# Key compression of a hybrid decoder step: steps moved ahead of and into the projection, copies shared by three engines, stores moved behind page loads

## The chip, the cores and the metric

One Trainium2 chip, one of its cores. The metric is device microseconds of one execution of the whole program; the kernel before has a median of 736.03 us over three runs (735.76 to 736.95).

## What is computed

One inference step of a one-layer decoder for 512 prompt tokens and 8 x 8 sample tokens. Cut to what matters here:

```
p = rmsnorm(x) @ w_in                     # 1024 x 1816: q, kv_cmp, kv_slc, kv_win, gates, u
full_cmp = concat(cache_cmp_kv[page_table], kv_cmp)        # 8 x 16 pages of 128 rows, k and v
blk = full_cmp in blocks of 64 rows + cmp_pos_emb
kc = rmsnorm(einsum('bnlkd,lde->bnke', blk_keys, w_cmp_k))  # key compression
vc = einsum('bnlkd,lde->bnke', blk_values, w_cmp_v)         # value compression
attention over kc/vc, over the 16 best blocks, over a window; gates; pooling mixer on u
h = x + concat(A, P) @ w_out;   y = h + mixture of 16 experts (rmsnorm(h))
```

## The kernel before, in words

Each engine has a program written out by hand, with semaphores between them. TensorE runs, in this order: the input projection as 4 column quarters c times 5 row tiles i (tiles 0 to 3 of 128 prompt rows, tile 4 of the 64 sample rows); the first steps of the key compression; four stages g of the pooling mixer, each with some compression steps inside; five "turns" i, in which q and k of a tile are transposed, each with some compression steps; a small product that spreads the gates (line 1014); then attention of the prompt in NP = 32 units u, of which the scores run AHEAD = 3 units ahead. After that come the sample attention (from L1166), the output projection (L1321) and the experts (L1420).

A compression step (r, d), with r = 0 for keys and 1 for values and d = 0 to 63, is four small matmuls (`compress`, L958). It multiplies the slice w_cmp[r][:, d, :] with a chunk: column d of every head of all cached rows, copied together (128 x 268 values) by another engine into a ring of RING = 13 chunks. Chunk d can be written only after step d - 13 has read its place (`chunk_free`, semaphore chunk_used). All 64 key chunks are copied by GpSimd (`regroup`, L2465): 13 before it normalises the keys of the selected and window branches (L2495, L2498), the rest behind. The value chunks are shared: even ones by GpSimd, d % 4 == 1 by VectorE (L2078), d % 4 == 3 by ScalarE (L1641). Value compression is done in units u = 12 to 19, eight steps in each, and a helper engine copies the chunks of unit u + 1 at the end of its own work for unit u.

The 64 key steps stand so: 13 behind the projection (AT_HEAD), 6 in each mixer stage (AT_MIX), 3 in each turn (AT_TURN), and 12 (`compress_fill`) as three groups of 4 behind the scores of units 0, 1 and 2.

VectorE, behind the gate product, takes for each unit and each of two key heads the scores out of a PSUM bank with a running extreme (`logits_of`, L2018), for three units ahead; between them it copies the sample queries (L1891). The scores of a unit use banks 0 and 1, one for each head, and each half of the array rows serves one head. Then, in program order, `raw(0)` takes the compressed keys from PSUM (L1849, L1852), squares them (L2052), and only then comes the logits_of of unit 3. TensorE's product over those squares (L1023) stands behind the transposes of unit 0.

The cached values overwrite the cached keys in the same memory, so the page loads of the values wait for the last key chunk (`regrouped_at(0, HD - 1)`), on SyncE (b = 2, 4, 6, 0; L733) and on GpSimd (b = 3, 5, 7, 1; L2445). SyncE's queue also loads w_cmp_k (L738; behind heads_ms, since it overwrites the squares of q), and between the mixer and the value pages it issues the stores of the new pool rows and of the new k/v rows (L762, 24 stores).

```
store(kvp("new_cmp_kv_prompt"), proj[:, 0:4, CCMP:CCMP + 256])
...
sp.wait_ge(regrouped, regrouped_at(0, HD - 1))
for b in (2, 4):
    load_cmp(b, 1)
```

Of the kernel before, what the change touches and what calls it, by code (L numbers as in the profile page):

```python
# [16 lines left out]
NS = DB * DS  # L17
# [37 lines left out]
AT_HEAD, AT_MIX, AT_TURN = 13, 6, 3  # L55
DONE = AT_HEAD + 4 * AT_MIX + TILES * AT_TURN
# [78 lines left out]

def compress_head():

    return [(0, d) for d in range(AT_HEAD)]


def compress_mix(g):

    return [(0, d) for d in range(AT_HEAD + AT_MIX * g, AT_HEAD + AT_MIX * (g + 1))]


def compress_turn(i):

    return [(0, d) for d in range(DONE - AT_TURN * (TILES - i), DONE - AT_TURN * (TILES - i - 1))]


def compress_fill():

    return [(0, d) for d in range(DONE, HD)]

# [13 lines left out]
def psum_plan():  # L168
# [16 lines left out]
    for c in range(1, 4):  # L185
        for i in range(TILES):
            add(("in", c, i))
    for par in range(2):
        add(("cmp", 0, par), bank=6 + par)
# [93 lines left out]
def hybrid_step(nc, a, out, scratch):  # L283

    with ExitStack() as ctx:
# [121 lines left out]

        def chunk_free(eng, r, d):

            n = r * (HD - 1) + d - RING  # L410
            if d < RING:
                if r:
                    for par in range(2):
                        filled(eng, ("cmp", 0, par))
            else:
                eng.wait_ge(chunk_used, n + 1)

        def by_pool(r, d):

            return r == 0 or d % 2 == 0  # L420

        def regrouped_at(r, d):

            return d + 3 if r == 0 else HD + 3 + d // 2 + 1
# [254 lines left out]
        def _(sp):  # L679
# [92 lines left out]
            store(kvp("new_cmp_kv_prompt"), proj[:, 0:4, CCMP:CCMP + 256])  # L772
            store(kvs("new_cmp_kv_sample"), proj[0:NS, 4, CCMP:CCMP + 256])
            store(out["new_pool_sample"][:, 0:7, :], a["state_pool"][:, 8:15, :])
            sp.wait_ge(k_ready, 4 * TILES)
            store(kvp("new_slc_kv_prompt"), proj[:, 0:4, CSLC:CSLC + 256])
            store(kvs("new_slc_kv_sample"), proj[0:NS, 4, CSLC:CSLC + 256])
            store(kvp("new_win_kv_prompt"), proj[:, 0:4, CWIN:CWIN + 256])
            for b in range(DB):
                store(out["new_win_kv_sample"][b, 504:512].rearrange("q c h d -> q (c h d)"), proj[8 * b:8 * b + 8, 4, CWIN:CWIN + 256])  # L780
# [9 lines left out]
            load_cmp(0, 1)  # L790

# [17 lines left out]
            sp.wait_ge(by_vector, HD // 4)  # L809
            sp.wait_ge(by_scalar, HD // 4)  # L810
# [93 lines left out]
        def _(pe):  # L904
# [12 lines left out]

            xT(0)
            for c in range(4):
                for i in range(TILES):  # L920
                    n = ROWS[i]
                    if c == 0:
                        for half in range(2):
                            taken(pe, ("xT", i, half))
# [19 lines left out]

            def compress(r, d):

                if d == 0:
                    pe.wait_ge(ld_wcmp, 32 * (r + 1))
                    for par in range(2):
                        opened(pe, ("cmp", r, par))  # L950
                if by_pool(r, d):
                    pe.wait_ge(regrouped, regrouped_at(r, d))
                else:
                    pe.wait_ge((by_vector, by_scalar)[d % 4 // 2], d // 4 + 1)
                for par in range(2):
                    rows = slice(64 * par, 64 * par + 64)
                    for g in range(2):
                        last = pe.matmul(ps(("cmp", r, par))[64 * g:64 * g + 64, 0:2 * SIDE], w_cmp[r][rows, d, :],  # L958
                                         chunks[r][d % RING][rows, g, :], start=d == 0, stop=d == HD - 1)
                    if d == HD - 1:  # L960
                        written(last, ("cmp", r, par))
                if d < HD - 1:
                    last.then_inc(chunk_used, 1)
# [164 lines left out]
            for u in range(AHEAD):  # L1128
                p_scores(u)
                for r, d in share(compress_fill(), AHEAD, u):  # L1130
                    compress(r, d)
# [385 lines left out]
        def _(sc):  # L1517
# [18 lines left out]
            for c in range(4):  # L1536
                for i in range(TILES):
                    n = ROWS[i]
                    if (c * TILES + i) % 2 == 0:
                        filled(sc, ("in", c, i))  # L1540
                        for q in range(2 if i == 4 else 0):
                            r = slice(NS * q, NS * q + NS)
                            last = sc.activation(proj[0:NS, 4, c * WC + q * WH:c * WC + (q + 1) * WH], ps(("in", c, 4))[r, 0:WH], ACT.Copy,
                                                 scale=rstd[r, 0, 4:5])
                        if i < 4:
                            last = sc.activation(proj[0:n, i, c * WC:(c + 1) * WC], ps(("in", c, i))[0:n, 0:WC], ACT.Copy,
                                                 scale=rstd[0:n, 0, i:i + 1])
                        read(last, ("in", c, i))
                if c == 2:
# [213 lines left out]
        def _(ve):  # L1763
# [29 lines left out]
            for c in range(4):  # L1793
                for i in range(TILES):
# [3 lines left out]
                    if (c * TILES + i) % 2 == 1:  # L1798
# [8 lines left out]
                        read(last, ("in", c, i))  # L1807
                if c == 2:
# [606 lines left out]
        def _(po):  # L2415
# [83 lines left out]
            for d in range(RING, HD):  # L2499
                regroup(0, d)  # L2500
# [202 lines left out]
```

## Time and profile before

| what | value |
|---|---|
| median of 3 runs | 736.03 us |
| the profiled execution's own time | 733.98 us |
| its span | 732.0 us (1.98 us lie around it) |
| TensorE busy | 701.5 us, 96% of the span |
| VectorE, ScalarE, GpSimd busy | 267.0, 170.6, 236.9 us |
| TensorE's mean granted clock | 0.993 |
| TensorE's work of the projection ends | 124.8 us |
| key compression ends on TensorE | about 164 us |
| value compression on TensorE | 208.5 to 239.3 us |
| experts begin | 447.9 us |

How to read it: times are us from the span's start. PE is TensorE, DVE VectorE, ACT ScalarE, POOL GpSimd, SP (SPq) SyncE's DMA queue. "[2.15 <-POOL xh L2465]" behind an instruction says that its engine sat idle for 2.15 us just before it and what ended that. Matmuls overlap, so rows of PE start before the row above has ended.

### The profile page before, as it was taken

How to read it: one execution, taken by the hardware profiler on the slowest of the kernel's cores; microseconds unless marked ns; L12 is line 12 of the kernel's file. 1: busy time of each engine (PE TensorE's matmuls, PEld its weight loads, DVE VectorE, ACT ScalarE, POOL GpSimd, SP SyncE). 2: the span in 40 equal slices, each digit the busy share in tenths (PEclk: the TensorE clock that was granted, in tenths of full speed). 3: DMA queues.
4: the chain of work that ended last, by engine and by line, in shares of the span. 5: the costliest groups of instructions: out<-in, count | busy, mean ns of one | idle time of the engine just before them, and what ended most of it. 6: DMA issues, size and time to landing. Idle time of an engine off the chain costs nothing.

```text
span 732.0 us, 16640 instructions
## 1 busy us (share of the span) xinstructions
PE 701.5 (96%) x6596; PEld 397.6 (54%) x6596; DVE 267.0 (36%) x720; ACT 170.6 (23%) x365; POOL 236.9 (32%) x393
## 2 busy tenths in 40 slices
PE   6999999998989889998999989999999999999998
PEld 3555455874766556877455553455544555444542
DVE  1200044048668868875133283111001111011157
ACT  3200030237556554443100111010001000010100
POOL 2456256898585766861000001000000000000050
PEclk9999999999999899999999999999999999999999
DMA  9958614068910998988991183899999999999784
GB/s 281 270 172 250 196 35 89 2 185 225 240 57 4 247 315 270 304 261 215 388 381 49 64 324 102 328 326 380 407 420 420 416 422 419 427 416 422 329 279 139
DMA packets 86067, 191.79 MB, mean 262 GB/s; under 512 B 15702, under 2 KB 59110, under 8 KB 81501
## 3 DMA queue, kind: packets, MB, share of 16 engines
q1 hardware_dynamic: 70549, 150.62, 57.9%
q0 software_dynamic: 12160, 31.97, 13.8%
q10 hardware_dynamic: 3280, 8.13, 2.8%
q8 instruction: 53, 0.87, 0.5%
q14 instruction: 25, 0.20, 0.1%
HBM read 174.09 MB, written 16.70 MB: 261 GB/s over the span
## 4 chain that ended last, share of the span: by engine, by line
PE 53%; DMA 6%; DVE 4%; SPq 2%; issue 2%; ACT 1%; POOL 0%; DVEq 0%; ACTq 0%; POOLq 0%
PE bank L1420 29%; PE bank L1321 8%; DMA arena<-in_w_down 3%; SPq L797 2%; PE bank L1263 2%; PE bank L1404 1%; PE bank L1512 1%; DMA xh<-in_state_win_kv 1%; PE bank L1350 1%; PE bank L1312 1%; PE bank L1341 1%; PE bank L1141 1%; PE bank L1111 1%; DMA arena<-expert_rows,row_i 1%; PE bank L1166 1%
## 5 line engine op out<-in xcount | busy, mean ns | idle before, releaser
L1420 PE MATMUL bank<-arena,proj 128*32 128x256 f32 (+1 forms) x2352 | 237.0, 479 | 1.8 <-DVE proj L2340 0.8
L1420 PEld LDWEIGHTS bank<-arena,proj 128*32 128x32 f32 x2352 | 103.3, 110 | 95.2 <-issue 76.8
L2535 POOL DMA_INDIRECT proj<-normed_rows,idx x12 | 11.5, 954 | 299.3 <-PE bank L1404 190.7
L941 PE MATMUL bank<-arena,amT 128*128 128x454 f32 x256 | 101.1, 553 | 0.8 <-DVE amT L1782 0.8
L2350 DVE TENSOR_TENSOR proj<-proj,bank 128x256 f32<-128x256 f32 x24 | 10.0, 420 | 208.7 <-PE bank L1420 208.6
L2445 POOL DMA_DIRECT2D arena<-in_cache_cmp_kv x128 | 68.6, 536 | 51.9 <-issue 44.2
L941 PEld LDWEIGHTS bank<-arena,amT 128*128 128x128 f32 x256 | 48.6, 192 | 49.3 <-issue 48.0
L2452 POOL DMA_DIRECT2D arena<-in_cache_slc_kv x96 | 56.9, 595 | 18.3 <-PE bank L958 6.3
L1420 PE MATMUL bank<-amT,proj 128*32 128x512 f32 (+1 forms) x336 | 56.5, 532 | 0.0
L1420 PE MATMUL bank<-queries_and_bias,proj 128*32 128x512 f32 (+1 forms) x384 | 56.5, 486 | 0.0
L2465 POOL COPY arena<-arena 128x268 f32<-128x268 f32 x64 | 37.9, 657 | 23.9 <-PE bank L938 16.5
L1588 ACT ACTIVATE arena<-arena,st 128x512 f32<-128x512 f32 (+3 forms) x48 | 26.6, 555 | 35.1 <-DVE st L2018 35.0
L1733 ACT ACTIVATE proj<-bank 128x512 f32<-128x512 f32 x24 | 14.3, 598 | 82.6 <-PE bank L1420 82.6
L1420 PEld LDWEIGHTS bank<-queries_and_bias,proj 128*32 128x32 f32 x384 | 21.4, 110 | 17.3 <-issue 13.7
L1420 PEld LDWEIGHTS bank<-amT,proj 128*32 128x32 f32 x336 | 19.4, 110 | 19.1 <-issue 17.4
L1719 ACT ACTIVATE proj<-bank 128x512 f32<-128x512 f32 x12 | 7.2, 597 | 96.8 <-PE bank L1404 96.8
L1321 PE MATMUL bank<-arena,amT 128*128 128x512 f32 x64 | 29.0, 595 | 0.0
L2546 POOL DMA_INDIRECT arena<-expert_rows,row_i x8 | 7.9, 990 | 57.5 <-DMA expert_rows<-proj 55.3
L2018 DVE CUSTOM_DVE_ANT_0 arena<-bank,queries_and_bias 128x512 f32<-128x512 f32 (+3 forms) x48 | 21.8, 488 | 12.9 <-PE bank L1098 11.9
L1726 ACT ACTIVATE proj<-bank 128x512 f32<-128x512 f32 x12 | 7.2, 598 | 77.4 <-PE bank L1420 77.4
L1141 PE MATMUL bank<-mats,arena 128*128 128x128 f32 x120 | 19.6, 296 | 4.5 <-ACT proj L1603 4.3
L2465 POOL COPY xh<-arena 128x268 f32<-128x268 f32 x32 | 22.5, 753 | 3.8 <-PE bank L958 3.8
(382 smaller groups left out, 1017.3 us busy)
## 6 DMA issues: line engine op xcount, KB each, us to landing
arena<-in_w_up SPq DMA_DIRECT2D x13, 2048.0 KB, 19.0
arena<-in_w_down SPq DMA_DIRECT2D x13, 2048.0 KB, 19.2
arena<-in_w_gate SPq DMA_DIRECT2D x10, 2048.0 KB, 18.4
arena<-in_cache_cmp_kv POOLq DMA_DIRECT2D x128, 64.0 KB, 2.5
arena<-in_cache_cmp_kv SPq DMA_DIRECT2D x128, 64.0 KB, 2.2
amT<-in_w_gate SPq DMA_DIRECT2D x3, 2048.0 KB, 15.6
queries_and_bias<-in_w_gate SPq DMA_DIRECT2D x3, 2048.0 KB, 14.1
expert_rows<-proj ACTq DMA_DIRECT2D x11, 512.0 KB, 9.7
```

What stands on the lines that cost most here:

```text
L797: sp.dma_start(pages[b % 4][:, first:first + count, k, :], src)\
L941: last = pe.matmul(ps(("in", c, i))[0:n, 0:WC], xnT[:, k, i * P:i * P + n], w_in[c % 2][:, k, :], start=k == 0, stop=k == KC - 1)
L1141: last = pe.transpose(ps(("p_T", u, k))[:, c * P:(c + 1) * P], pS[u % 4][:, k, c * P:(c + 1) * P], ident)
L1263: pe.matmul(ps(name)[64 * s:64 * s + 64, 0:P], PT[:, k // 4, c0:c0 + 64], value_pages(2 * t + s, k // HALF_PAGES, k % HALF_PAGES), start=k ...
L1321: last = pe.matmul(ps(("h", i, half))[0:n, :], amT[:, k, i * P:i * P + n], out_matrix(k, half), start=k == 0, stop=k == KC - 1)
L1420: ins = pe.matmul(dst[part, :], rows[:, part], own if q < TRIO else shared, start=start, stop=stop)
L1588: sc.activation(z, z, ACT.Exp, bias=st[:, m:m + 1], scale=-1.0, accum_out=st[:, d:d + 1]).then_inc(p_e, 1)
L1733: sc.activation(ytok[:, half * 512:(half + 1) * 512], BY[half][:, :], ACT.Copy).then_inc(y_taken, 1)
L2018: read(ve.tensor_tensor_reduce(pS[u % 4][:, k, 0:n], ps(("p_s", u, k))[:, 0:n], dist[:, SEQ - n:SEQ], -SLOPES[g + G * k], 3e38, ALU.add, A ...
L2445: po.dma_start(sides[:, b // 4, b % 4 * PAGES + k, :], src).then_inc(ld_last, 16)
L2452: po.dma_start(pages[b % 4][:, first:first + count, k, :], src)\
L2465: po.tensor_copy(chunk_out(r, d), chunk_in(d)).then_inc(regrouped, 1)
```

## The change

- The constants AT_HEAD, AT_TURN and DONE go; AT_MIX becomes 8.
- Steps d = 0 to 12 run inside the projection, between row tiles 2 and 3 of the last column quarter (`compress_amid`); steps 13 to 25 run behind the projection, 26 to 57 in the mixer stages, eight in each, and 58 to 63 are shared over the five turns. The twelve steps between the scores of units 0 to 2 are gone from there.
- Chunks 13 to 19 are copied by VectorE and 20 to 25 by ScalarE, each behind row tile 2 of the last quarter in its own program. GpSimd copies 0 to 12 and 26 to 63.
- The two PSUM banks of the key compression (6 and 7) are planned ahead of the last two tiles of the projection.
- On SyncE 14 stores (new_cmp_kv, new_slc_kv, new_win_kv) move from ahead of the value page loads to behind them. The nine stores of new pool rows and the copy of state_pool stay.

```diff
-AT_HEAD, AT_MIX, AT_TURN = 13, 6, 3
-DONE = AT_HEAD + 4 * AT_MIX + TILES * AT_TURN
+AT_MIX = 8
+MIXED = 2 * RING + 4 * AT_MIX
+KEYS_BY_VECTOR, KEYS_BY_SCALAR = range(RING, RING + 7), range(RING + 7, 2 * RING)
...
+def compress_amid():
+
+    return [(0, d) for d in range(RING)]
...
 def compress_head():
-    return [(0, d) for d in range(AT_HEAD)]
+    return [(0, d) for d in range(RING, 2 * RING)]
...
 def compress_turn(i):
-    return [(0, d) for d in range(DONE - AT_TURN * (TILES - i), DONE - AT_TURN * (TILES - i - 1))]
-def compress_fill():
-    return [(0, d) for d in range(DONE, HD)]
+    return share([(0, d) for d in range(MIXED, HD)], TILES, i)
...
+        def keys_ready(eng):
+            eng.wait_ge(regrouped, regrouped_at(0, 0) - 1)
+            eng.wait_ge(ld_cache, 64 * 16)
+            eng.wait_ge(ld_last, 64 * 16)
...
         def regrouped_at(r, d):
-            return d + 3 if r == 0 else HD + 3 + d // 2 + 1
+            if r == 0:
+                return d + 3 - (0 if d < RING else RING)
+            return HD + 3 - RING + d // 2 + 1
...
             for c in range(4):
                 for i in range(TILES):
                     n = ROWS[i]
+                    if c == 3 and i == 3:
+                        for r, d in compress_amid():
+                            compress(r, d)
...
             for u in range(AHEAD):
                 p_scores(u)
-                for r, d in share(compress_fill(), AHEAD, u):
-                    compress(r, d)
...
+                    if c == 3 and i == 2:
+                        keys_ready(sc)
+                        for d in KEYS_BY_SCALAR:
+                            chunk_free(sc, 0, d)
+                            sc.activation(chunk_out(0, d), chunk_in(d), ACT.Copy).then_inc(by_scalar, 1)
...
+                    if c == 3 and i == 2:
+                        keys_ready(ve)
+                        for d in KEYS_BY_VECTOR:
+                            chunk_free(ve, 0, d)
+                            ve.tensor_copy(chunk_out(0, d), chunk_in(d)).then_inc(by_vector, 1)
...
-            for d in range(RING, HD):
+            for d in range(2 * RING, HD):
                 regroup(0, d)
```

On SyncE the two lines for new_cmp_kv, the wait for k_ready and the twelve stores of new_slc_kv and new_win_kv stand behind `load_cmp(0, 1)` instead of ahead of the wait for the last key chunk.

## Rows read from the trace of the kernel before

**Rows 1.** The page: busy time of each engine.
```profile
PE 701.5 (96%) x6596; PEld 397.6 (54%) x6596; DVE 267.0 (36%) x720; ACT 170.6 (23%) x365; POOL 236.9 (32%) x393
```
**Rows 2.** PE's waits up to 330 us: total, times, longest.
```profile
PE bank L1141 <- ACT proj L1603: 4.3, 9, 0.6
```
**Rows 3.** Timeline of PE, last quarter to mixer: start, us, line, form, count.
```profile
96.99 24.67 PE L941 MATMUL bank<-arena,amT 128*128 128x454 f32 x64
...
124.81 3.20 PE L958 MATMUL bank<-arena,xh 64*64 64x134 f32 x104
...
130.42 1.60 PE L958 MATMUL bank<-arena,xh 64*64 64x134 f32 x48
...
135.52 1.60 PE L958 MATMUL bank<-arena,xh 64*64 64x134 f32 x48
```
**Rows 4.** Timeline of PE, units 0 to 4 of the prompt's scores.
```profile
159.32 1.67 PE L1098 MATMUL bank<-kTs,queries_and_bias 64*128 64x512 f32 x4
...
167.66 0.71 PE L1023 MATMUL bank<-xh,mats 128*128 128x264 f32 x2 [1.00 <-DVE xh L2052]
```
**Rows 5.** Timeline of DVE in the same stretch.
```profile
158.50 0.69 DVE L2018 CUSTOM_DVE_ANT_0 arena<-bank,queries_and_bias 128x512 f32<-128x512 f32 x1 [0.52 <-PE bank L1098]
...
160.47 0.69 DVE L2018 CUSTOM_DVE_ANT_0 arena<-bank,queries_and_bias 128x512 f32<-128x512 f32 x1 [0.43 <-PE bank L1098]
...
163.15 0.69 DVE L2018 CUSTOM_DVE_ANT_0 arena<-bank,queries_and_bias 128x512 f32<-128x512 f32 x1 [0.99 <-PE bank L1098]
...
167.17 0.43 DVE L2052 TENSOR_TENSOR xh<-xh 128x264 f32<-128x264 f32 x1
```
**Rows 6.** Windows: busy time, PEclk, DMA share, GB/s; landing of w_cmp_k.
```profile
116.00:116.50 0.50, 0.50 (x2) 0.19 (x1) 0.47 (x2) 0.00 (x0) 0.40 (x1) 1.00 1.78 360
116.50:117.00 0.50, 0.50 (x3) 0.26 (x2) 0.50 (x2) 0.00 (x0) 0.42 (x2) 1.00 0.00 0
```
**Rows 7.** Timeline of POOL: key chunks, and the value pages' end.
```profile
146.27 11.85 POOL L2465 COPY arena<-arena 128x268 f32<-128x268 f32 x20 [1.52 <-PE bank L958]
...
206.86 0.62 POOL L2470 COPY arena<-proj 128x512 f32<-128x512 f32 x1 [1.67 <-DMA arena<-in_cache_cmp_kv]
```
**Rows 8.** Timeline of SP's queue.
```profile
145.87 0.35 SPq L759 DMA_DIRECT2D queries_and_bias<-in_c_dist  x1
...
150.91 0.87 SPq L762 DMA_DIRECT2D out_new_pool_sample<-in_state_pool  x1
...
158.79 17.88 SPq L733 DMA_DIRECT2D arena<-in_cache_cmp_kv  x32
```
**Rows 9.** Timeline of PE, units 11 to 13: the first value steps.
```profile
201.97 1.51 PE L1111 MATMUL bank<-proj 128*64 128x256 f32 x12
...
205.78 0.58 PE L1141 MATMUL bank<-mats,arena 128*128 128x128 f32 x2 [0.65 <-ACT proj L1603]
208.51 3.56 PE L958 MATMUL bank<-xh,arena 64*64 64x134 f32 x64 [2.15 <-POOL xh L2465]
212.00 2.09 PE L1111 MATMUL bank<-proj 128*64 128x256 f32 x12
...
214.81 2.06 PE L958 MATMUL bank<-xh,arena 64*64 64x134 f32 x64
```
**Rows 10.** Timeline of DVE: the first value chunks.
```profile
207.56 1.86 DVE L2078 COPY xh<-arena 128x268 f32<-128x268 f32 x2 [1.60 <-POOL arena L2470]
...
221.51 0.83 DVE L2078 COPY xh<-arena 128x268 f32<-128x268 f32 x2
```
**Rows 11.** Windows: the two stretches in which PE's granted clock was low.
```profile
210.00:212.00 2.00, 2.00 (x33) 1.65 (x33) 1.85 (x3) 2.00 (x7) 2.00 (x3) 0.50 0.00 0
...
246.00:248.00 2.00, 2.00 (x9) 1.35 (x10) 1.88 (x10) 0.85 (x2) 2.00 (x4) 0.50 1.06 317
```
**Rows 12.** Timeline of PE ahead of and in the second stretch.
```profile
242.53 1.17 PE L1098 MATMUL bank<-kTs,queries_and_bias 64*128 64x256 f32 x4 [0.98 <-DVE st L2018]
244.34 1.52 PE L1141 MATMUL bank<-mats,arena 128*128 128x128 f32 x6 [0.63 <-ACT proj L1603]
```

More of the change, by code:

```diff
@@ L133, in share @@
     return items[len(items) * k // n:len(items) * (k + 1) // n]
+def compress_amid():
+    return [(0, d) for d in range(RING)]
 def compress_head():
-    return [(0, d) for d in range(AT_HEAD)]
+    return [(0, d) for d in range(RING, 2 * RING)]
 def compress_mix(g):
-    return [(0, d) for d in range(AT_HEAD + AT_MIX * g, AT_HEAD + AT_MIX * (g + 1))]
+    return [(0, d) for d in range(2 * RING + AT_MIX * g, 2 * RING + AT_MIX * (g + 1))]
 def compress_turn(i):
-    return [(0, d) for d in range(DONE - AT_TURN * (TILES - i), DONE - AT_TURN * (TILES - i - 1))]
-def compress_fill():
-    return [(0, d) for d in range(DONE, HD)]
+    return share([(0, d) for d in range(MIXED, HD)], TILES, i)
 def compress_steps(u):
@@ L186, in psum_plan @@
         for i in range(TILES):
-            add(("in", c, i))
-    for par in range(2):
-        add(("cmp", 0, par), bank=6 + par)
+            if c == 3 and i == 3:
+                for par in range(2):
+                    add(("cmp", 0, par), bank=6 + par)
+            add(("in", c, i), pool=8 if c < 3 else 6)
     nxt[0] = 0
@@ L416, in chunk_free, with maker, made_at @@
                 eng.wait_ge(chunk_used, n + 1)
-        def by_pool(r, d):
-            return r == 0 or d % 2 == 0
+        def maker(r, d):
+            if r == 0:
+                return by_vector if d in KEYS_BY_VECTOR else by_scalar if d in KEYS_BY_SCALAR else regrouped
+            return (regrouped, by_vector, regrouped, by_scalar)[d % 4]
         def regrouped_at(r, d):
-            return d + 3 if r == 0 else HD + 3 + d // 2 + 1
+            if r == 0:
+                return d + 3 - (0 if d < RING else RING)
+            return HD + 3 - RING + d // 2 + 1
+        def made_at(r, d):
+            signal = maker(r, d)
+            if signal is regrouped:
+                return regrouped_at(r, d)
+            keys = KEYS_BY_VECTOR if signal is by_vector else KEYS_BY_SCALAR
+            return d - keys[0] + 1 if r == 0 else len(keys) + d // 4 + 1
         SLC = 2 * 4096
@@ L771, in _ @@
                 store(out["new_pool_sample"][b, 7:15, :], proj[8 * b:8 * b + 8, 4, CU:CU + 512], st_pool)
-            store(kvp("new_cmp_kv_prompt"), proj[:, 0:4, CCMP:CCMP + 256])
-            store(kvs("new_cmp_kv_sample"), proj[0:NS, 4, CCMP:CCMP + 256])
             store(out["new_pool_sample"][:, 0:7, :], a["state_pool"][:, 8:15, :])
[L775 to L780, printed above, removed]
             sp.wait_ge(regrouped, regrouped_at(0, HD - 1))
@@ L790, in _ @@
             load_cmp(0, 1)
+            store(kvp("new_cmp_kv_prompt"), proj[:, 0:4, CCMP:CCMP + 256])
+            store(kvs("new_cmp_kv_sample"), proj[0:NS, 4, CCMP:CCMP + 256])
+            sp.wait_ge(k_ready, 4 * TILES)
+            store(kvp("new_slc_kv_prompt"), proj[:, 0:4, CSLC:CSLC + 256])
+            store(kvs("new_slc_kv_sample"), proj[0:NS, 4, CSLC:CSLC + 256])
+            store(kvp("new_win_kv_prompt"), proj[:, 0:4, CWIN:CWIN + 256])
+            for b in range(DB):
+                store(out["new_win_kv_sample"][b, 504:512].rearrange("q c h d -> q (c h d)"), proj[8 * b:8 * b + 8, 4, CWIN:CWIN + 256])
             def load_slc(b, first, count):
@@ L808, in _ @@
             sp.wait_ge(regrouped, regrouped_at(1, HD - 2))
-            sp.wait_ge(by_vector, HD // 4)
-            sp.wait_ge(by_scalar, HD // 4)
+            sp.wait_ge(by_vector, made_at(1, HD - 3))
+            sp.wait_ge(by_scalar, made_at(1, HD - 1))
             load_slc(0, 0, 2)
@@ L916, in xT, with compress @@
                     written(last, ("xT", i, half))
+            def compress(r, d):
+                if d == 0:
+                    pe.wait_ge(ld_wcmp, 32 * (r + 1))
+                    for par in range(2):
+                        opened(pe, ("cmp", r, par))
+                pe.wait_ge(maker(r, d), made_at(r, d))
+                for par in range(2):
+                    rows = slice(64 * par, 64 * par + 64)
+                    for g in range(2):
+                        last = pe.matmul(ps(("cmp", r, par))[64 * g:64 * g + 64, 0:2 * SIDE], w_cmp[r][rows, d, :],
+                                         chunks[r][d % RING][rows, g, :], start=d == 0, stop=d == HD - 1)
+                    if d == HD - 1:
+                        written(last, ("cmp", r, par))
+                if d < HD - 1:
+                    last.then_inc(chunk_used, 1)
             xT(0)
@@ L921, in _ @@
                     n = ROWS[i]
+                    if c == 3 and i == 3:
+                        for r, d in compress_amid():
+                            compress(r, d)
                     if c == 0:
@@ L943, in _ @@
                     written(last, ("in", c, i))
[L945 to L963, printed above, removed]
             for r, d in compress_head():
```

## The prediction

> **What bounds the kernel now.** I read the page first: TensorE is busy for 701.5 us, 96% of the span [rows 1], so a step moved along its program costs or gains nothing by itself. What can change is its idle time and its clock. Its list of waits up to 330 us is short, and the largest entry there is spread over nine places [rows 2]. The timeline shows the one place that this change aims at: TensorE reaches the first value steps at 208.51 - 2.15 = 206.36 us and waits 2.15 us for GpSimd's chunk. The eight steps then take 3.56 us where the next eight take 2.06, and the product behind them takes 2.09 us where the same product took 1.51 earlier [rows 9]. In the windows view the granted clock is 0.50 there, 1.2 of 2.4 GHz [rows 11]. GpSimd's own wait shows why it is late: the last value page lands at 206.86 [rows 7]. The pages start at 158.79 [rows 8], just behind the last key chunk (146.27 + 11.85 = 158.12) [rows 7]. So ideally that place would shrink from 5.64 us (206.36 to 212.00) to 2.06, and 0.58 would come back in the product: 4.2 us in all. The question is what the change pays before it gets there.
>
> **Part by part, against the profiled execution.** Its own time is 733.98 us (span 732.0), 2.05 below the median; I take the difference over to the median.
>
> *Steps moved forward.* A step costs 3.20 / 13 = 0.25 us of TensorE [rows 3]. Before the gate product now stand all 64 steps instead of 52, so that point comes 12 x 0.25 = 3.0 us later. Nothing is added in total; the 3.0 us are taken from the stretch with the scores of units 0 to 2.
>
> *The wait for w_cmp_k, new.* Row tile 2 of the last quarter ends at 96.99 + 3/4 x 24.67 = 115.5 [rows 3]. Bytes of w_cmp_k still move between 116.0 and 116.5 and none after [rows 6]; nothing else is being loaded, and nothing in the change makes that load earlier. So TensorE stands from 115.5 to about 116.6: 1.1 us (0.5 if the last piece lands at the beginning of that window, 1.5 with a slow completion). All behind it moves: the gate product is 4.1 us late.
>
> *The copies moved to VectorE and ScalarE.* VectorE is free for chunks at about 118, seven copies of 0.83 to 0.93 us [rows 10] end by 124.6; ScalarE's six end earlier. TensorE needs them from 129 on. They cost nothing; the cover is the two row tiles of 6.2 and 3.3 us behind them. GpSimd restarts with chunk 26 when step 13 has run, near 129.5, at 11.85 / 20 = 0.59 us a chunk [rows 7]. A mixer stage lasts 135.52 - 130.42 = 5.1 us [rows 3], with two more steps 5.6, and eats eight chunks in that time, GpSimd makes nine in that time: no wait. Its last chunk waits for step 50, in the fourth stage. The pooling products of that stage end at 145.87 now [rows 8], then at 145.87 + 3.2 (13 steps) + 1.1 (wait) + 1.5 (six more steps in three stages) = 151.7, so the last chunk is there at 152.7, 5.4 us earlier.
>
> *SyncE's queue.* From the load at 145.87 to the end of the state_pool copy it needs at most 5.9 us [rows 8], so value pages start on SyncE by 157.6 (1.2 us earlier or better), on GpSimd 5.4 us earlier. The last page then lands between 201.5 and 205.7. The 14 stores behind it meet an empty queue; nobody waits for them until the late part of w_out, far behind.
>
> *Units 0 to 2, the price.* Here VectorE sets the pace. From the extreme of unit 0 (158.50) to the end of the key squares (167.60) it needs 9.10 us, and in that only 0.43 and 0.99 us are waits [rows 5]. TensorE's 12 steps stood in its own waiting between these scores. Taken out, they speed VectorE up a little: unit u + 1 may start on a bank when VectorE has read it (0.69 us + 0.07), its scores take 1.15 us (159.32 to 160.47) [rows 4, 5], so units follow each other at 1.91 us, against 1.97 and 2.68 now. That returns 0.8 us (none and 1.4 are the bounds, no wait recovered and both). The compressed keys are ready earlier, but raw(0) keeps its place behind unit 2 in VectorE's program, so this buys nothing. The product L1023, at 167.66 now, comes 4.1 - 0.8 = 3.3 us later, and with it the scores of unit 4.
>
> *Units 3 to 11.* Same work on all engines, 3.3 us later. TensorE reaches the value steps at 209.7.
>
> *The value steps.* The pages are there, GpSimd's chunks too. But VectorE and ScalarE copy theirs at the end of their unit 11: now VectorE is free for it at 207.56 - 1.60 = 205.96 [rows 10], then at 209.3. Its chunks 1 and 5 are done at 210.1 and 211.0, steps 5 to 7 take 0.8, so the eight steps end at 211.8 against 212.00. The product behind runs at full clock: 0.58 less.
>
> Sum: 209.7 is 3.3 late; the place takes 2.1 instead of 5.64 (-3.5); the product -0.6: **-0.8 us**. All behind is tied to TensorE's pace (page loads behind the last value chunk, expert matrices behind products), so it moves as a whole. 736.03 - 0.8 = 735.2.
>
> **Rivals.**
> *Faster.* The scores stretch hides the removed steps: if VectorE has more slack than I read, TensorE gets the 3.0 us back there and reaches the value steps 1.1 us late, at 207.5. VectorE's copies start at 207.1, the steps end at 209.7, 2.3 early, with 0.6 from the clock -2.9: 733.1. For it: TensorE's program is shorter there by 12 steps, and the wait of 1.00 before L1023 [rows 4] looks like slack. Against: that wait is on VectorE, which is busy for 7.7 of 9.1 us [rows 5]. The second stretch of low clock [rows 11] going away would be worth 3 us more at best (clock 0.993 over 732 us is 5.1 us for both).
>
> *Slower: a clock drop among the first scores.* The clock fell ahead of 246 us when TensorE had been idle for 0.98 and 0.63 us with scores of 1.17 us between [rows 12]. Afterwards the stretch of units 0 to 2 is of that kind: 0.95 idle behind unit 0, 0.2 twice, and 1.1 before L1023. If the clock falls there, scores take 2.3 instead of 1.15 us, and they are in the cycle with VectorE: 3.06 instead of 1.91 us, over two or three units +2.3 to +3.5. With the sum, +2.1: 738.1. It decides if the granted clock is 0.5 in any part of 162 to 171 us. Against: 1.00 us idle before L1023 brought no drop now [rows 4].
> The Trainium skill (TensorE: Matmul & The Clock Gate, Part 1) has the clock halved after a stretch in which TensorE stood idle throughout; by that rule none of these gaps costs anything and this rival is void, with the sum at 735.2. The trace disagrees: TensorE had worked for more than half of the last three us ahead of that drop [rows 12].
>
> *The work is not done by the end of the turns.* If GpSimd, restarted at 129.5, fell behind its 0.59 us (VectorE's copies beside it are over by then), TensorE would stand in the fourth stage, and the pages would start no earlier: shift 3.3 stays, value steps from 209.7 as above, and each us of standing is one lost: 736.5 or so. Against: 5.6 us per stage against 4.7 of copies.
>
> **How the numbers follow.** About 0.2% (1.5 us) is what a measurement of this kernel tells from no change. The sum case, within 1.5 us of before, has 0.45; its own range is 734.0 to 736.8, from the bounds of the w_cmp_k wait (-0.6, +0.4), of VectorE's recovery (-0.6, +0.8) and of its copies (0.2). Faster by more (VectorE's slack, or less low clock later) 0.28. Slower by more: the clock among the scores 0.20, GpSimd or others 0.07. The range reaches from 731.9 (faster rival with part of the second low stretch) to 738.8 (three units at half clock).
>
> **What would show it.** A PE wait on w_cmp_k near 115.5 of about 1 us; no wait on w_cmp_v's chunks by GpSimd near 210; SyncE's value pages starting at 156 to 157.6; L1023 starting near 171, still waiting for the key squares; short PE waits on VectorE's and ScalarE's chunks in the first eight value steps. L1023 at 169 or less, or a clock of 0.5 near 165, would prove the sum wrong on its main term.

## The result, and the profile after

| what | before | after |
|---|---|---|
| median of 41 runs each | 736.17 us | 739.05 us |
| ratio after / before, 95% interval | | 1.0031 [1.0016, 1.0045] |
| the profiled execution: time, span, mean granted clock | 733.98, 732.0, 0.993 | 740.47, 738.8, 0.984 |
| key compression done on TensorE | about 164 us | 165.5 us |
| first value steps: start, wait ahead, duration | 208.51, 2.15, 3.56 | 217.21, none, 2.06 |
| the scores behind the product behind them [rows 9] | 214.02 | 220.65 |

The change makes the kernel 0.31% slower, some 2.3 us. Two of the 41 runs after, 743.63 and 743.90 us, count as slow and are left out of the ratio; the medians lie 2.9 us apart. The profiled execution after lies 1.4 us above its median and the one of before 2.2 us below its own, so the two traces show a larger difference (6.8 us of span) than the medians do. The reason for that is the clock, and it is treated below.

The page after, busy time of each engine, and the granted clock in forty slices (a slice is 18.5 us; the two large dips are slices 7 and 10, 111 to 129 and 166 to 185 us; two shorter ones, at 250.8 to 254.3 and at 445.4 to 448.8 us, don't show at this grain):

```profile
PE 707.8 (96%) x6596; PEld 401.4 (54%) x6596; DVE 269.3 (36%) x727; ACT 173.4 (23%) x371; POOL 229.6 (31%) x380
...
PEclk9999998997999999999999999999999999999999
```

TensorE is 6.3 us busier than before [rows 1] with the same 6,596 matmuls: they ran more slowly. Its timeline after, from the last quarter of the projection to the first value steps:

```profile
97.02 18.57 PE L982 MATMUL bank<-arena,amT 128*128 128x454 f32 x48
118.62 6.08 PE L949 MATMUL bank<-arena,xh 64*64 64x134 f32 x104 [3.03 <-DMA xh<-in_w_cmp_k]
124.62 6.37 PE L982 MATMUL bank<-arena,amT 128*128 128x454 f32 x16
...
134.14 3.20 PE L949 MATMUL bank<-arena,xh 64*64 64x134 f32 x104
...
165.39 0.96 PE L1035 MATMUL bank<-gate,amT 64*128 64x24 f32 x7
...
168.35 8.40 PE L1119 MATMUL bank<-kTs,queries_and_bias 64*128 64x512 f32 x12 [0.94 <-DVE st L2047]
...
178.45 0.97 PE L1044 MATMUL bank<-xh,mats 128*128 128x264 f32 x2
...
217.21 2.06 PE L949 MATMUL bank<-xh,arena 64*64 64x134 f32 x64
219.20 1.51 PE L1132 MATMUL bank<-proj 128*64 128x256 f32 x12
220.65 0.49 PE L1119 MATMUL bank<-kTw,queries_and_bias 64*128 64x128 f32 x4
```

Read downwards, this is the account of the loss. Row tile 2 ends at 115.59. The 13 steps (each shows as eight matmuls in the trace) wait 3.03 us for w_cmp_k and then take 6.08 us, where 104 matmuls of the same form take 3.20 at 134.14. The gate product stands at 165.39 against 156.30 before: 9.1 us late, of which 3.0 are the twelve steps, 3.0 the wait and 2.9 the slower steps. The twelve score matmuls of units 1 to 3 are one row of 8.40 us, and the product over the key squares (L1044, the L1023 of [rows 4]) begins at 178.45, 10.8 us late. Then the place that the change aims at gives back what was hoped for: no wait for GpSimd, 2.06 us for the eight steps, 1.51 for the product. Behind it the program is 220.65 - 214.02 = 6.6 us late, and the span ends 6.8 us later, which looks as if nothing more happened. But in between the delay falls to 5.0 us and rises again. The low stretch near 251 us is 3.4 us long where that of before [rows 11] goes from 243.9 to 250.7, and in 445 to 449 us the change has one that before has not: the twelve matmuls of 128x512 ahead of the experts take 5.32 us from 439.75 before and 7.01 us from 444.70 after.

The windows after show two things: w_cmp_k's last bytes, and the two long stretches of low clock.

```profile
116.50:116.60 0.10, 0.00 (x0) 0.00 (x0) 0.10 (x1) 0.00 (x0) 0.07 (x1) 1.00 0.79 164
116.60:116.70 0.10, 0.00 (x0) 0.00 (x0) 0.10 (x1) 0.00 (x0) 0.10 (x1) 1.00 0.00 0
...
119.00:121.00 2.00, 2.00 (x44) 2.00 (x40) 1.50 (x3) 0.00 (x0) 1.71 (x3) 0.50 0.00 0
...
168.00:170.00 2.00, 1.65 (x4) 0.79 (x4) 1.18 (x6) 1.52 (x4) 1.80 (x4) 0.73 0.80 232
...
172.00:174.00 2.00, 2.00 (x4) 0.78 (x4) 0.85 (x4) 1.10 (x3) 1.80 (x4) 0.50 0.87 241
```

The last bytes move at 116.6, and TensorE is released at 118.6. The 2.0 us between lie behind the last byte. The granted clock is 0.50 (1.2 of 2.4 GHz) in the first steps and among the scores. It had fallen during the wait already: it averages 1.00 in 117.0 to 117.5 us, 0.73 in 117.5 to 118.0 and 0.50 in 118.0 to 118.5.

VectorE after: its copies of key chunks (7 in 3.16 us), the extremes of units 1 and 2, and the key squares.

```profile
119.50 3.16 DVE L1836 COPY arena<-arena 128x268 f32<-128x268 f32 x7 [1.42 <-PE bank L949]
...
169.92 0.69 DVE L2047 CUSTOM_DVE_ANT_0 arena<-bank,queries_and_bias 128x512 f32<-128x512 f32 x1 [0.82 <-PE bank L1119]
...
172.78 0.69 DVE L2047 CUSTOM_DVE_ANT_0 arena<-bank,queries_and_bias 128x512 f32<-128x512 f32 x1 [0.70 <-PE bank L1119]
...
177.27 0.43 DVE L2081 TENSOR_TENSOR xh<-xh 128x264 f32<-128x264 f32 x1
```

Now VectorE waits for TensorE's scores in every unit, and the starts of units 1 and 2 lie 2.86 us apart. TensorE no longer waits for the squares: they were done at 177.7, and the slow TensorE came at 178.45.

SyncE's queue after, and GpSimd (its key chunks and the one wait for the value pages):

```profile
157.74 3.96 SPq L782 DMA_DIRECT2D out_new_pool_sample<-proj  x8
161.74 0.77 SPq L782 DMA_DIRECT2D out_new_pool_sample<-in_state_pool  x1
162.75 17.34 SPq L753 DMA_DIRECT2D arena<-in_cache_cmp_kv  x32
...
208.32 0.43 SPq L782 DMA_DIRECT2D out_new_cmp_kv_prompt<-proj  x1
```
```profile
134.77 21.81 POOL L2494 COPY arena<-arena 128x268 f32<-128x268 f32 x37 [13.88 <-PE bank L949]
156.97 0.66 POOL L2494 COPY arena<-arena 128x268 f32<-128x268 f32 x1 [0.40 <-PE bank L949]
...
210.09 0.62 POOL L2499 COPY arena<-proj 128x512 f32<-128x512 f32 x1 [2.47 <-DMA arena<-in_cache_cmp_kv]
```

SyncE's queue holds 23 stores between the mixer and the value pages before: 10 for the pools, which stay, and 13 for the new k/v rows, which the change moves (the text ahead and the expectations say 24 and 14). The last key chunk is done at 157.6, 0.5 us earlier than before; the value pages start on SyncE at 162.75, 4.0 us later than before [rows 8], because the pool stores now end at 162.5. The pages' end (210.09) is 3.2 us later than before [rows 7], but TensorE comes 10.8 us later, and the wait is gone.

**The clock over all runs.** Each run has a mean granted clock. Over the 78 runs of the kernel before that were made beside the experiments, a straight line through time against clock falls by 454 us per unit of clock (standard error 37); the runs at 0.985 average 738.3 us, those at 0.991 736.6 and those at 0.995 734.0. The mean clock is 0.9913 in these 78 runs and 0.9888 in the runs after, so the clock goes with 0.0025 x 454 = 1.1 us of the 2.4 us between the mean times (736.1 and 738.5). The rest, 1.3 us, is there at equal clock. This is a fit and no trace; it is used as a size only.

### The profile page after: what moved, and what is told of

It is laid out like the page before. It is cut to its first block, busy times and chain, and to the rows that moved or that the text cites. A ratio compares the mean times of both kernels' runs of the same rounds, so it can differ in the third digit from the quotient of the medians.

```text
span 738.8 us, 16644 instructions
## 1 busy us (share of the span) xinstructions
PE 707.8 (96%) x6596; PEld 401.4 (54%) x6596; DVE 269.3 (36%) x727; ACT 173.4 (23%) x371; POOL 229.6 (31%) x380
## 4 chain that ended last, share of the span: by engine, by line
PE 56%; DVE 4%; DMA 2%; issue 2%; ACT 1%; POOL 0%; SPq 0%; DVEq 0%; ACTq 0%; POOLq 0%
PE bank L1439 32%; PE bank L1340 7%; PE bank L1282 2%; PE bank L1423 2%; PE bank L1369 1%; PE bank L1531 1%; DMA xh<-in_state_win_kv 1%; PE bank L1360 1%; PE bank L1331 1%; DMA arena<-expert_rows,row_i 1%; PE bank L1185 1%; PE bank L1218 1%; PE bank L1160 1%; PE bank L1465 1%; PE bank L1188 1%
## 5 line engine op out<-in xcount | busy, mean ns | idle before, releaser
L2494 POOL COPY arena<-arena 128x268 f32<-128x268 f32 x51 | 30.2, 683 | 31.3 <-PE bank L979 17.0
```

What stands on the lines that cost most here:

```text
L2494: po.tensor_copy(chunk_out(r, d), chunk_in(d)).then_inc(regrouped, 1)
```

## The experiments

The question was which part costs: the place of the first 13 steps (with its wait, and the clock behind it), the twelve steps that left the scores, or SyncE's queue. All ratios are to the kernel before, run on the same chip (23 to 28 runs of it against 6 to 12 of each kernel), with 95% intervals.

One caution for all the traces below: the last quarter of the projection starts at 96.7 to 98.1 us in them, before anything that these edits touch. Absolute times of two profiles can differ by that much for no reason of the change.

| kernel | base | median us | ratio to before |
|---|---|---|---|
| amid_later | after | 732.70 | 0.9954 [0.9930, 0.9977] |
| fillers_back | after | 738.41 | 1.0017 [0.9996, 1.0038] |
| both | after | 732.28 | 0.9947 [0.9919, 0.9974] |
| stores_back | after | 746.77 | 1.0133 [1.0104, 1.0161] |
| before_no_fill | before | 736.26 | 0.9987 [0.9965, 1.0008] |
| before_amid | before | 742.15 | 1.0074 [1.0045, 1.0104] |
| raw_early | amid_later | 734.99 | 0.9989 [0.9969, 1.0008] |
| wcmp_split | after | 732.21 | 0.9947 [0.9926, 0.9969] |
| keep_clock | after | 736.36 | 1.0014 [0.9993, 1.0035] |
| before_stores | before | 734.95 | 0.9997 [0.9977, 1.0017] |

**amid_later: the first 13 steps one row tile later.** The same on VectorE and ScalarE for their copies, and in the plan of the banks.

```diff
-                    if c == 3 and i == 3:
+                    if c == 3 and i == 4:
                         for r, d in compress_amid():
...
-                    if c == 3 and i == 2:
+                    if c == 3 and i == 3:
                         keys_ready(ve)
```

> The changed kernel with steps 0 to 12 one row tile later (between tiles 3 and 4 of the last quarter), the copies of VectorE and ScalarE and the two banks with them. Theory (the 3.03 us that TensorE waits for w_cmp_k near 116 us, and the clock of 0.5 behind it, are what the change lost): tile 3 ends near 121.8, w_cmp_k is ready at 118.6, so the wait is gone, the 13 steps take 3.2 us and not 6.08, and the time is 5 to 6 us below the changed kernel: 733 to 734.5. Rival (the scores of units 0 to 2 without their steps are the loss, the wait is given back later): 737 to 739. Rival (ScalarE's and VectorE's copies): these start later and could hold up the steps 13 to 25; then a new wait stands near 130 us.

TensorE's timeline of this kernel:

```profile
121.33 3.20 PE L949 MATMUL bank<-arena,xh 64*64 64x134 f32 x104
...
161.88 1.73 PE L1119 MATMUL bank<-kTs,queries_and_bias 64*128 64x512 f32 x4 [0.94 <-DVE st L2047]
163.80 1.73 PE L1119 MATMUL bank<-kTs,queries_and_bias 64*128 64x512 f32 x4 [0.18 <-DVE st L2047]
165.71 1.73 PE L1119 MATMUL bank<-kTs,queries_and_bias 64*128 64x512 f32 x4 [0.18 <-DVE st L2047]
...
169.46 0.71 PE L1044 MATMUL bank<-xh,mats 128*128 128x264 f32 x2 [0.99 <-DVE xh L2081]
...
208.03 2.44 PE L949 MATMUL bank<-xh,arena 64*64 64x134 f32 x64
```

No wait for w_cmp_k, 3.20 us for the steps, and full clock in this stretch. The units follow each other at 1.92 and 1.91 us, and the eight value steps wait for no chunk of GpSimd. The kernel is 0.46% faster than before. So the loss hangs on the place of those 13 steps, or on that of the copies that moved with them, and not on the rest of the change.

**fillers_back: the twelve steps between the scores again, the place as in the change.**

```diff
-AT_MIX = 8
+AT_MIX = 6
+TURNED = 52
...
                 p_scores(u)
+                for r, d in share(compress_fill(), AHEAD, u):
+                    compress(r, d)
```

> The changed kernel with 12 steps put back between the scores of units 0 to 2 (6 in each mixer stage, 2 in the turns); the wait for w_cmp_k stays. Theory (both places lose, through their clock): the wait of 3 us and the slow steps behind it stay, the scores run at full clock, the gate product comes 3 us earlier, and 1.5 to 3.5 us come back: 735.5 to 737.5. Rival (only the wait at w_cmp_k costs; the scores are set by VectorE in both forms): 739, no gain. Rival (only the scores cost): 733 to 735.

The wait for w_cmp_k is 3.45 us here, with a clock of 0.50 in 120 to 122 us; among the scores the clock stays at 1.00. The last key chunk is done only at 160.9, 3.3 us later than in the change, and the wait at the value steps is back:

```profile
119.81 4.68 PE L955 MATMUL bank<-arena,xh 64*64 64x134 f32 x104 [3.45 <-DMA xh<-in_w_cmp_k]
...
214.29 3.65 PE L955 MATMUL bank<-xh,arena 64*64 64x134 f32 x64 [2.58 <-POOL xh L2502]
```

Its interval overlaps that of the change (1.0016 to 1.0045), so it is not shown to be better. The 1.5 to 3.5 us that were expected back did not come in any measurable size; the median lies next to the rival of no gain.

**both: the two edits together.**

> Both edits together: steps 0 to 12 one tile later, and 12 steps back between the first scores. Theory: neither wait nor low clock before 200 us, the value steps without GpSimd's wait: 4 us below the kernel before at best, 731.5 to 734, and a mean granted clock of 0.995 or more. Rival (value steps start no earlier, since the gain there came only from TensorE being late): no wait is saved, 735 to 736.5.

It is as good as amid_later, and their intervals overlap almost wholly. The expectation of no wait and no low clock at the value steps was wrong, though. TensorE waits 0.93 us for GpSimd's chunk, and the eight steps take 3.65 us, most of them at half clock:

```profile
207.54 3.65 PE L955 MATMUL bank<-xh,arena 64*64 64x134 f32 x64 [0.93 <-POOL xh L2502]
```

So in this kernel the wait at the value steps shrinks from 2.15 to 0.93 us but does not go. With the first 13 steps late enough for w_cmp_k, it makes no measurable difference whether the twelve steps stand among the scores or ahead of them.

**stores_back: the 13 stores ahead of the value pages again.**

```diff
+            store(kvp("new_cmp_kv_prompt"), proj[:, 0:4, CCMP:CCMP + 256])
...
             sp.wait_ge(regrouped, regrouped_at(0, HD - 1))
```

> The changed kernel with the 14 stores ahead of the value pages on SyncE again. Theory (TensorE comes to the value steps at about 217 us, some 7 us behind the last page, so the stores' place is without effect): SyncE's pages start 7 to 8 us later, at 170, the last lands near 215; the time stays at 738 to 740. Rival (the stores behind the pages cost by traffic beside the value steps): 1 to 2 us faster. Rival (they are what brought the pages forward): a wait for pages of 1 us or more at the value steps, 740 to 742.

This was expected to do nothing, and it costs 1.0% against the change. Even the rival that had it matter put it at 742 us at most. SyncE's queue, and what it does to TensorE:

```profile
166.43 4.96 SPq L782 DMA_DIRECT2D out_new_win_kv_sample<-proj  x8
171.62 17.87 SPq L753 DMA_DIRECT2D arena<-in_cache_cmp_kv  x32
```
```profile
221.54 3.85 PE L949 MATMUL bank<-xh,arena 64*64 64x134 f32 x64 [5.63 <-POOL xh L2494]
```

The pool stores begin only at 157.3, the 13 others end at 171.4, and the pages start 8.9 us later than in the change. TensorE comes at 221.54 - 5.63 = 215.91, and the last page arrives 4 us after it. The steps behind this wait run at half clock too. Before the change those stores were hidden by the wait for the last key chunk; in the change the chunk is done earlier than the queue, and they no longer are.

**before_no_fill: the kernel before with its twelve steps moved into the turns.**

```diff
-    return [(0, d) for d in range(DONE - AT_TURN * (TILES - i), DONE - AT_TURN * (TILES - i - 1))]
+    return share([(0, d) for d in range(AT_HEAD + 4 * AT_MIX, HD)], TILES, i)
...
-                for r, d in share(compress_fill(), AHEAD, u):
-                    compress(r, d)
```

> The kernel before, with only the 12 steps between the scores of units 0 to 2 moved up into the turns (27 steps over the five turns); no step in the projection, copies and stores as before. Theory (without the steps the scores leave TensorE idle in small pieces and its clock falls there): the product over the key squares (at 167.66 in the kernel before) comes 2.2 us later at full clock and 4 to 5 later with a clock of 0.5; since the value steps wait 2.15 us for pages, which start no earlier, the time is 0 to 3 us above before: 736 to 739. Rival (VectorE has slack there): 735.5 to 736.5 and the product at 168.7 or less.

The units run at 1.91 us, and the product over the squares starts at 170.61, 2.95 us later than before, still behind a wait of 0.92. Of these 2.95 us, 1.1 were there when the last quarter of the projection began (98.11 against 96.99), so they don't belong to the edit. From the gate product to the product over the squares it takes 10.46 us (160.15 to 170.61) against 11.36 before (156.30 to 167.66):

```profile
160.15 0.96 PE L1014 MATMUL bank<-gate,amT 64*128 64x24 f32 x7
...
170.61 0.71 PE L1023 MATMUL bank<-xh,mats 128*128 128x264 f32 x2 [0.92 <-DVE xh L2050]
```

So the scores stretch gives back 0.9 of the 3.0 us, the 0.8 that the prediction worked out and not the 3.0 of its faster rival: VectorE has no more slack there. The wait at the value steps is 2.88 us instead of 2.15, and the total is the same within the interval.

**before_amid: the kernel before with only its first 13 steps in the projection.**

```diff
+                    if c == 3 and i == 3:
+                        for r, d in compress_head():
+                            compress(r, d)
...
-            for r, d in compress_head():
-                compress(r, d)
```

> The kernel before, with only its first 13 steps moved into the projection, between row tiles 2 and 3 of the last quarter; the rest of the steps, all copies and stores as before. Theory (the completion of w_cmp_k comes 2 us behind its last byte, and the idle piece halves the clock): a wait of 3.0 us near 116 and slow steps behind it, 4 to 6 us later at the mixer; 2 us of it are swallowed by the wait for value pages only if these come no later, but the chunks are copied behind TensorE's steps, so pages are late too: 738 to 742. Rival (the loss needs the copies on VectorE and ScalarE): 736 to 737.

Moving these steps costs 0.74% with nothing else of the change in it. Its TensorE and one window:

```profile
118.75 3.20 PE L932 MATMUL bank<-arena,xh 64*64 64x134 f32 x104 [3.21 <-DMA xh<-in_w_cmp_k]
...
132.90 0.68 PE L978 MATMUL bank<-queries_and_bias,proj 128*128 128x128 f32 x4 [1.43 <-DVE proj L1803]
...
216.01 3.85 PE L932 MATMUL bank<-xh,arena 64*64 64x134 f32 x64 [4.93 <-POOL xh L2466]
```
```profile
119.00:121.00 2.00, 2.00 (x80) 2.00 (x76) 0.00 (x0) 0.00 (x0) 1.78 (x4) 1.00 0.00 0
```

Not all of this loss is that of the place inside the projection. A second wait appears, 1.43 us for VectorE behind the projection, where the 13 steps stood before and where the change has 13 others. And the pages start on SyncE at 164.60, behind the stores, where the last key chunk was done at 163.0. The wait for w_cmp_k is of nearly the same length as in the change, yet the clock stayed at 1.00 behind it. So the wait doesn't always bring the lower clock.

**raw_early: amid_later, with the compressed keys taken and squared by VectorE ahead of unit 1.** This removes TensorE's wait ahead of L1044.

```diff
             for u in range(AHEAD):
+                if u == 1:
+                    raw(0)
+                    for par in range(2):
+                        taken(ve, ("cmp", 0, par))
+                    ve.tensor_tensor(ktmp, kcr, kcr, ALU.mult).then_inc(kc_sq, 1)
                 logits_of(u)
```

> As amid_later, and VectorE takes the compressed keys out and squares them ahead of the scores of unit 1 instead of behind unit 2. Theory (VectorE's chain through units 0 to 2, the keys and the squares sets the pace): the product over the squares no longer waits, but the scores of unit 1 are taken 2.4 us later, so the chain is as long as before and the time within 1 us of amid_later. Rival (the keys' place behind unit 2 is what keeps the change from gaining): 1.5 to 3 us faster than amid_later.

```profile
166.81 2.68 PE L1119 MATMUL bank<-kTs,queries_and_bias 64*128 64x512 f32 x4 [1.29 <-DVE st L2047]
169.67 2.68 PE L1119 MATMUL bank<-kTs,queries_and_bias 64*128 64x512 f32 x4 [0.18 <-DVE st L2047]
...
174.02 0.61 PE L1044 MATMUL bank<-xh,mats 128*128 128x264 f32 x2
```

The wait ahead of L1044 is gone, but one of 1.29 us stands among the scores instead, and they run at half clock (2.68 against 1.73 us). It is 2.3 us slower than amid_later by the medians; the two intervals just overlap. It was expected within 1 us of amid_later. Moving the squares forward brings nothing.

**wcmp_split: w_cmp_k loaded in two parts, the place as in the change.** Slices 40 to 63, which overwrite nothing still in use, go earlier; slices 0 to 39 stay where they were.

```diff
             load_win(3)
+            load_wcmp(0, EARLY_D, HD)
             sp.wait_ge(heads_ms, 1)
-            load_wcmp(0)
+            load_wcmp(0, 0, EARLY_D)
```

> The changed kernel, steps and copies as in the change; only the load of w_cmp_k is cut: its slices d = 40 to 63 are loaded behind the last quarter of w_in, and slices 0 to 39 where the whole was loaded. Theory (the change loses by the wait for w_cmp_k and the low clock behind it): 40 of 64 slices take 0.62 of the 9.0 us that the bytes took, so they are in at about 113.2 and signalled 2 us later, at 115.2; the wait is 0 to 0.3 us, the steps take 3.2, and the time is that of amid_later, a ratio of 0.993 to 0.998 to before. Rival (amid_later gained by its later copies or its place, not by the missing wait): a ratio of 1.000 to 1.004.

```profile
115.56 3.20 PE L951 MATMUL bank<-arena,xh 64*64 64x134 f32 x104
...
208.56 2.45 PE L951 MATMUL bank<-xh,arena 64*64 64x134 f32 x64
...
212.39 0.49 PE L1121 MATMUL bank<-kTw,queries_and_bias 64*128 64x128 f32 x4
```

Same place, same work, no wait: 0.53% faster than before and, by the ratios, 0.8% faster than the change. This settles it: the wait for w_cmp_k, and what followed from it, is what made the change slow. The mean granted clock over the 11 runs is 0.9969, against 0.9888 in the change. By the fit above, that difference goes with 3.7 us; with the 3.0 us of the wait it makes 6.7, and the mean times lie 6.6 us apart (738.5 and 731.9).

**keep_clock: the change, with four discarded matmuls of 128x454 ahead of the first step.** They fill part of the wait.

```diff
                     if c == 3 and i == 3:
+                        opened(pe, ("cmp", 0, 0))
+                        for k in range(4):
+                            pe.matmul(ps(("cmp", 0, 0))[:, 0:WC], xnT[:, k, 0:P], w_in[1][:, k, :], start=True, stop=True)
```

> The changed kernel with four more matmuls of 128x454 (0.77 us each, their result is written over) on TensorE ahead of step 0, in the place of most of its wait for w_cmp_k. Theory (two parts of the loss: 3 us of standing and about 3 us of half clock behind it): TensorE arrives at step 0 at 118.6 as in the change, but the 13 steps take 3.2 us and not 6.08; the time falls by 1.5 to 3 us against the changed kernel, a ratio of 0.998 to 1.001. Rival (the clock falls in any case, or its loss is swallowed by later waits): as the change, 1.002 to 1.005.

```profile
119.17 3.20 PE L949 MATMUL bank<-arena,xh 64*64 64x134 f32 x104
...
166.02 8.41 PE L1122 MATMUL bank<-kTs,queries_and_bias 64*128 64x512 f32 x12 [0.94 <-DVE st L2050]
```

The steps ran at full clock, and the scores were slow all the same, with the same 8.4 us as in the change. So the low clock among the scores does not need the low clock in the first steps. The ratio is lower than the change's, but the intervals overlap (0.9993 to 1.0035 and 1.0016 to 1.0045), so how much the clock behind the wait costs on average is not settled by this kernel.

**before_stores: the kernel before with only its 13 stores moved behind the pages.**

```diff
-            store(kvp("new_cmp_kv_prompt"), proj[:, 0:4, CCMP:CCMP + 256])
...
             sp.wait_ge(regrouped, regrouped_at(0, HD - 1))
...
+            store(kvp("new_cmp_kv_prompt"), proj[:, 0:4, CCMP:CCMP + 256])
```

> The kernel before with the 14 stores moved behind the value pages and nothing else. Theory (on SyncE the last store is out at 158.6, and the pages wait for the last key chunk at 158.1 anyway): the pages start 0.6 us earlier, 735.5 to 736.5, no difference that can be measured. Rival (the stores' traffic of 1.8 MB delays the pages' landing): the wait at the value steps shrinks by 1 us or more and the time falls to 733 to 735.

No difference. The queue is empty 7.4 us earlier (151.1 against 158.6), and the pages still start where they did, since the last key chunk gates them:

```profile
150.36 0.77 SPq L762 DMA_DIRECT2D out_new_pool_sample<-in_state_pool  x1
158.80 17.66 SPq L733 DMA_DIRECT2D arena<-in_cache_cmp_kv  x32
```

## Why the prediction was wrong

The forecast was 735.2 us, no change, with 738.8 as the upper end of its range; the median is 739.05 and the ratio +0.31%. Step by step:

- *Steps moved forward*, 3.0 us: right. With no wait, wcmp_split has the gate product at 159.46, 3.2 us later than before.
- *The wait for w_cmp_k, new*: **this step failed.** It said 1.1 us with 1.5 as the upper bound, and 3.03 was measured (3.21 to 3.45 in the three other kernels with it). I took the window in which the last bytes move [rows 6] as the end of the load. The bytes did end there, at 116.6, but the release came 2.0 us behind. The trace of the kernel before had the answer: it issues the load in two halves, at 106.3 and 106.8 us, and the two take 7.4 and 11.8 us from issue to landing, so the second half lands at 106.8 + 11.8 = 118.6, which is when TensorE was released. The Trainium skill (DMA: Bandwidth & Descriptors, the section on the anatomy of one DMA) gives a fixed cost of about 2 us, most of it between the last byte and the semaphore, for a DMA that GpSimd issues. This load is issued by SyncE; the trace has 2.0 us behind the last byte for it, so it agrees with that size. With 3.0 instead of 1.1 the sum is not -0.8 but +1.1 us, and at equal clock the fit above leaves +1.3.
- What the step left out is the clock behind that wait: 6.08 us for steps of 3.20 in the profiled execution, 2.9 more. The prediction put it at nothing, without a reason.
- *The copies moved to VectorE and ScalarE*, cost nothing: right. They took 0.45 us each on VectorE. The 0.83 to 0.93 of the prediction misreads [rows 10]: its rows are of two copies each, 1.86 and 0.83 us, so 0.93 and 0.42 for one.
- *SyncE's queue*: wrong in its result, pages by 157.6 against 162.75. It went by the mixer stage at 151.7, which came later by the larger wait and the slower steps. Without the wait they start at 155.73 (amid_later) and 156.34 (wcmp_split), which the forecast of "by 157.6" allows. The step counted the stores' move as harmless and no more; in the change it is necessary (stores_back).
- *Units 0 to 2, the price*: right where the clock holds. 1.91 us per unit was predicted, 1.92 and 1.91 were measured (amid_later). In the changed kernel's profile the rival of a clock drop among the first scores took place, with 0.50 between 170 and 178 us: the units came 2.86 us apart, and the stretch cost 1.7 us against the predicted gain of 0.8. Its price was put at +2.3 to +3.5 and measured at 1.7 + 0.8 = 2.5. It had a chance of 0.20, and its 738.1 us lies 1.0 from the median, but that nearness is luck: its sum has a wait that is 1.9 too small and leaves out the slow first steps, and the profiled execution to which it applies took 740.47.
- *Units 3 to 11*: right; from L1044 to the value place the delay stays at 10.8 us.
- *The value steps*, -3.5 and -0.6: right. 4.2 us came back, and the eight steps take 2.06 us in the change, 2.44 and 2.45 in amid_later and wcmp_split, where 2.1 was worked out. VectorE's and ScalarE's chunks, feared as the next wait, cost 0.4 us at most.

So at the scores behind the value place the profile stands at +6.6 us where the prediction had -0.8. The 7.4 between them are 1.9 of the wait, 2.9 of the clock in the first steps, 2.5 of the clock among the scores, and 0.1. The same working without a wait gives -0.8 - 1.1 = -1.9; the profiles of amid_later and wcmp_split stand at 211.84 and 212.39 there, -2.2 and -1.6 (-1.9 and -1.7 if each is counted from the start of its last quarter, 96.73 and 97.06). So the rest of the sum holds. Their medians are lower still, -3.7 us each on the same chip; their mean clocks are 0.9942 and 0.9969 against 0.9907 and 0.9916 of the kernel before on these chips, by the fit 1.6 and 2.4 us more. The upper bound of the prediction's own range is a slip: 735.2 + 0.4 + 0.8 + 0.2 is 736.6 and not 736.8.

The *Faster* rival (VectorE's slack) is refuted by before_no_fill, where 0.9 us came back and not 3.0; versions that are faster are so for another reason, the wait. *The work is not done by the end of the turns* did not happen: GpSimd made 37 of its 38 chunks in one run without a gap.

What stays open: why the clock falls at a given place in one execution and not in another. A wait of 3.0 to 3.5 us for w_cmp_k was followed by half clock in the change, in fillers_back and in stores_back, and by full clock in before_amid. Over all runs the change has a mean clock of 0.9888 and wcmp_split, which differs by the load alone, 0.9969, so the late load does lower the clock on average. How that is shared between the first steps and the places behind them, which also move in time, is not shown.

## What to carry to other kernels

Read the end of a load from what it releases or from its time to landing, and not from its last byte; where a step is moved close behind a load, ask first how near the load really is, and move the load or the step by one tile. A part of a change that costs nothing alone (the stores) can be what holds the rest together, so test it inside the change. Where TensorE is 96% busy and a gap of a few us appears in it, count the clock behind the gap as well as the gap.

## What the runs showed of the hardware

- Between w_cmp_k's last byte (116.6) and the release of TensorE (118.6) lie 2.0 us.
- The same kernel ran in 732.63 to 743.90 us over 41 runs, and the mean granted clock went with it: 1.000 for 732.63 us, 0.984 for 740.47, 0.979 for 743.31. The kernel before spread from 732.04 to 739.75.
- The clock can fall while TensorE works most of the time: it is at 0.73 on average in 168 to 170 us after the change, and from the gate product at 165.39 to that window TensorE's only wait was 0.94 us. Amid_later has the same wait at the same place, and its clock stayed at full speed. The Trainium skill (TensorE: Matmul & The Clock Gate, Part 1) ties the fall in its table to a stretch of idleness, which this trace doesn't have.
- The time of VectorE's copy of 128x268 went with what GpSimd did beside it. In amid_later GpSimd had stopped at 120.3, ahead of the seven key copies from 121.95 on, and each took 0.45 to 0.48 us. In wcmp_split the first five, from 118.06 on, took 0.68 to 0.69 us with GpSimd at work until 120.9, and the last two 0.46. The value copies of the kernel before took 0.93 us each at 207.56, with GpSimd copying too, and 0.42 each at 221.51, with GpSimd idle. No run varied GpSimd alone, so this is what went together and not a proven cause.
